# Four more modulation blocks of layer 2 summed on VectorE, in halves behind the first and second up step of each quarter

## The edit

Mod1 12 to 15 join mod2 0 to 11 on VectorE: 16 blocks in four sums, the first of them into the segment of mod1. Of the direct groups, those behind steps 17 and 23 (mod1 12 to 15, mod2 12 to 15) become one behind step 39 (mod2 12 to 15). One block of each quarter is summed in two halves, behind the first and the second pair of up steps, the others behind pairs of down steps of the first three quarters; the loads are issued in the order of the new list, and mod_rows, mod_columns and modulation for mod1 move to later steps.

```diff
-NEXT_MOD = {6 * n + 5: range(MOD_GAP + 4 * n, MOD_GAP + 4 * n + 4) for n in range(4)}
-SUM_BLOCKS = 12
+NEXT_MOD = {5: [("mod1", i) for i in range(4, 8)], 11: [("mod1", i) for i in range(8, 12)],
+            39: [("mod2", i) for i in range(12, 16)]}
+SUM_LIST = [("mod1", i) for i in range(12, 16)] + [("mod2", i) for i in range(12)]
+SUM_BLOCKS = len(SUM_LIST)
 SUM_PLACES = 3
-SUM_AFTER = {1: range(SUM_PLACES)}
-SUM_AFTER.update({16 * ((p - 3) // 4) + 2 * ((p - 3) % 4) + 17: range(p, p + 1) for p in range(SUM_PLACES, SUM_BLOCKS)})
-HOT_AFTER = {16 * n + 19: n for n in range(SUM_BLOCKS // 4)}
+SUM_STEPS = [16 * q + j for q in range(4) for j in (3, 9, 11, 13, 15)][0:SUM_BLOCKS]
+SUM_AFTER = {SUM_STEPS[p] + 4 if p else 1: p for p in range(SUM_BLOCKS)}
+HOT_AFTER = {SUM_STEPS[4 * m + 3] + 4: m for m in range(SUM_BLOCKS // 4)}
...
-                    for n in NEXT_MOD.get(j, ()) if later else ():
-                        mod(l + 1, *later[n])
-                    for p in SUM_AFTER.get(j, ()) if later else ():
+                    for name, i in NEXT_MOD.get(j, ()) if later else ():
+                        mod(l + 1, name, i)
+                    if later and j in SUM_AFTER:
+                        p = SUM_AFTER[j]
+                        name, i = SUM_LIST[p]
                         if p == 0:
                             sp.wait_ge(m_ready, (l + 1) * KT)
                         if p >= SUM_PLACES:
                             sp.wait_ge(block_summed, p - SUM_PLACES + 1)
-                        k0, c0 = (l + 1) * D + (p % 4) * 256, (p // 4 + 4) * 512
+                        k0, c0 = (l + 1) * D + (i % 4) * 256, (i // 4 + (4 if name == "mod2" else 0)) * 512
                         sp.dma_start(sum_w[p % SUM_PLACES].rearrange("p (k n) -> p k n", k=2),
                                      w_mod_r[k0:k0 + 256, c0:c0 + 512].rearrange("(k p) n -> p k n", p=P))\
                             .then_inc(sum_loaded[p % SUM_PLACES], 16)
...
-                def sum_products(n):
-
-                    dst = seg_ps[:, 1, :]
-                    pe.wait_ge(block_summed, 4 * n + 4)
+                def sum_products(m):
+
+                    name, i = SUM_LIST[4 * m]
+                    n = i // 4
+                    first = (name, i) == ("mod2", 0)
+                    dst = seg_ps[:, name == "mod2", :]
+                    pe.wait_ge(block_summed, 4 * m + 4)
                     for q in range(4):
-                        v, cols = (q % 2, slice(256 * (q // 2), 256 * (q // 2) + 256)) if n else (q % 2, slice(0, 512))
-                        row = hot[:, 31 - 4 * n - v:63 - 4 * n - v] if n or q < 2 else c4[:, 30:62]
-                        ins = nc.tensor.matmul(dst[32 * q:32 * q + 32, cols], row, mod_sum[:, v, cols], start=n == 0, stop=False,
+                        v, cols = (q % 2, slice(0, 512) if first else slice(256 * (q // 2), 256 * (q // 2) + 256))
+                        row = c4[:, 30:62] if first and q >= 2 else hot[:, 31 - 4 * n - v:63 - 4 * n - v]
+                        ins = nc.tensor.matmul(dst[32 * q:32 * q + 32, cols], row, mod_sum[:, v, cols], start=first, stop=False,
                                                skip_group_check=True)
                     ins.then_inc(sum_read, 1)
...
-                        for n in NEXT_MOD.get(16 * q + j, ()) if later else ():
-                            gemm_mod(l + 1, *later[n])
+                        for name, i in NEXT_MOD.get(16 * q + j, ()) if l + 1 < DEPTH else ():
+                            gemm_mod(l + 1, name, i)
                         if l + 1 < DEPTH and 16 * q + j in HOT_AFTER:
                             sum_products(HOT_AFTER[16 * q + j])
                         if l + 1 < DEPTH and (q, j) == (0, 3):
                             row_transposes(l + 1)
-                        if l + 1 < DEPTH and (q, j) == (1, 9):
+                        if l + 1 < DEPTH and (q, j) == (2, 1):
                             mod_columns(l + 1, 0)
...
-                    if of * 2 + part:
-                        done(name, (15, 31)[part], of=of)
+                    if of and part == 0:
+                        act.wait_ge(sum_read, 1)
+                        done("mod1", 11, of=of)
+                    elif part:
+                        done(name, 31, of=of)
                     else:
...
-                        if l + 1 < DEPTH and (q, b) == (1, 3):
-                            mod_rows(l + 1, 0)
...
                     for b in range(4):
+                        if l + 1 < DEPTH and (q, b) == (1, 3):
+                            mod_rows(l + 1, 0)
                         ahead("mlp", 16 * q + 8 + 2 * b + 1)
...
-                def sum_block(p):
+                def sum_block(p, halves=(0, 1)):
 
                     weights = sum_w[p % SUM_PLACES].rearrange("p (k n) -> p k n", k=2)
-                    dve.wait_ge(sum_loaded[p % SUM_PLACES], 16 * (p // SUM_PLACES + 1))
-                    if p == 0:
-                        dve.wait_ge(csil_ready, 1)
-                    elif p % 4 == 0:
-                        dve.wait_ge(sum_read, p // 4)
-                    for k in range(2):
+                    if 0 in halves:
+                        dve.wait_ge(sum_loaded[p % SUM_PLACES], 16 * (p // SUM_PLACES + 1))
+                        if p == 0:
+                            dve.wait_ge(csil_ready, 1)
+                        elif p % 4 == 0:
+                            dve.wait_ge(sum_read, p // 4)
+                    for k in halves:
                         a = 2 * (p % 4) + k
                         for v in range(2):
                             if a == 0:
@@ -2216,8 +2223,9 @@
                                                                      mod_sum[:, v, :], ALU.mult, ALU.add)
                         if k == 0:
                             link(ins)
-                    ins.then_inc(block_summed, 1)
-                    dve.wait_ge(block_summed, p + 1)
+                    if 1 in halves:
+                        ins.then_inc(block_summed, 1)
+                        dve.wait_ge(block_summed, p + 1)
...
+                        if l + 1 < DEPTH and b < 2:
+                            sum_block(SUM_STEPS.index(16 * q + 3), (b,))
                     for b in range(4):
-                        if l + 1 < DEPTH and (q, b) == (1, 2):
+                        if l + 1 < DEPTH and (q, b) == (2, 0):
                             modulation(l + 1, 0)
...
                         if l + 1 < DEPTH and q < 3:
-                            sum_block(4 * q + b)
```

More of the change, by code:

```diff
@@ L107, in unit_order @@
         out += run(l, "z", 8) + run(l, "gsb", 2, 2) + run(l, "so", 8) + run(l, "wo", 8)
-        mods = run(l + 1, "mod1", 16) + run(l + 1, "mod2", 4, SUM_BLOCKS) if l + 1 < DEPTH else []
-        out += mods[0:MOD_GAP]
+        out += run(l + 1, "mod1", MOD_GAP) if l + 1 < DEPTH else []
         for i in range(64):
-            out += run(l, "mlp", 1, i) + [mods[n] for n in NEXT_MOD.get(i, ()) if mods]
+            out += run(l, "mlp", 1, i) + [(l + 1,) + u for u in NEXT_MOD.get(i, ()) if l + 1 < DEPTH]
     return out
@@ L713, in _ @@
                             tall(l, name, 2 * b + kh, w, l * D + kh * 512, b * 256)
-                later = []
-                if l + 1 < DEPTH:
+                later = l + 1 < DEPTH
+                if later:
                     columns_in(l + 1)
                     params_in(l + 1)
-                    later = [("mod1", i) for i in range(16)] + [("mod2", i) for i in range(SUM_BLOCKS, 32 - MOD_START - LATE)]
-                    for name, i in later[0:MOD_GAP]:
-                        mod(l + 1, name, i)
+                    for i in range(MOD_GAP):
+                        mod(l + 1, "mod1", i)
                 for j in range(64):
@@ L1196, in _ @@
                         gemm_cm("wo", 2 * b + kh, bhi, blo, 4 * kh, kh == 0, kh == 1)
-                later = []
                 if l + 1 < DEPTH:
-                    later = [("mod1", i) for i in range(16)] + [("mod2", i) for i in range(SUM_BLOCKS, 32 - MOD_START - LATE)]
-                    for name, i in later[0:MOD_GAP]:
-                        gemm_mod(l + 1, name, i)
+                    for i in range(MOD_GAP):
+                        gemm_mod(l + 1, "mod1", i)
                 def out_transposes(k_range):
@@ L2250, in _ @@
                         if l + 1 < DEPTH and q < 3:
-                            sum_block(4 * q + b)
+                            sum_block(SUM_STEPS.index(16 * q + 8 + 2 * b + 1))
                         if l + 1 < DEPTH and q == 3:
```

## The program it belongs to

```python
def modulation(cvec, w_mod, b_mod):
    m = (jax.nn.silu(cvec) @ w_mod + b_mod)[..., None, :]
    return jnp.split(m, MOD_CHUNKS, axis=-1)

def layer(x, cvec, p, ctx):
    sh1, sc1, g1, sh2, sc2, g2 = modulation(cvec, p['w_mod'], p['b_mod'])
    h = rmsnorm(x, p['norm1_g']) * (1.0 + sc1) + sh1
    mix, ctx_tensors = token_mixers(h, p, ctx)
    x = x + g1 * mix
    h = rmsnorm(x, p['norm2_g']) * (1.0 + sc2) + sh2
    x = x + g2 * (jnp.square(jax.nn.relu(h @ p['w_mlp1'])) @ p['w_mlp2'])
    return x, ctx_tensors
```

## Baseline

| what | value |
|---|---|
| median of 3 runs | 1421.28 us (1419.25 to 1423.43) |
| the profiled execution | 1420.89 us, span 1419.0 us |
| TensorE busy | 1399.3 us (99%) |
| VectorE busy | 926.5 us (65%) |
| ScalarE busy | 670.0 us (47%) |
| chain that ended last, by engine | PE 92%, DVE 4%, ACT 2%, DMA 1% |
| split on VectorE, L1699 (wlo) | x288, mean 1233 ns |
| load into sum_w (arena_g from in_w_mod), issue to landing | x13, median 5.0 us |

### Profiler output for the unedited kernel

One profiled execution on the slowest core, in us unless ns is written; L12 is line 12 of the kernel. 1 busy time (PEld: TensorE's weight loads), 2 busy tenths in 40 slices (PEclk: granted clock), 3 DMA queues, 4 the chain that ended last, 5 costly groups with the idle time before them and its releaser, 6 DMA issues.

```text
span 1419.0 us, 20852 instructions
## 1 busy us (share of the span) xinstructions
PE 1399.3 (99%) x8177; PEld 1298.2 (91%) x8177; DVE 926.5 (65%) x1531; ACT 670.0 (47%) x1249; POOL 117.9 (8%) x102
## 2 busy tenths in 40 slices
PE   6999999999999999999999999999999999999998
PEld 3988888888899999999989998899889999999998
DVE  6676666775566675767666876678746675656563
ACT  4746555353645424252536565454445453435252
POOL 0000203320001000000010111051200100000000
PEclk9999999999999999999999999999999999999999
DMA  9665427765347667744435442356343443443431
GB/s 363 195 221 159 145 76 241 219 197 175 115 130 233 203 231 262 244 158 150 124 98 178 115 118 74 90 171 200 106 146 106 128 125 119 130 123 122 131 119 46
DMA packets 191192, 222.97 MB, mean 157 GB/s; under 512 B 11262, under 2 KB 156790, under 8 KB 191094
## 3 DMA queue, kind: packets, MB, share of 16 engines
q1 hardware_dynamic: 191094, 221.64, 49.6%
HBM read 217.58 MB, written 4.03 MB: 156 GB/s over the span
## 4 chain that ended last, share of the span: by engine, by line
PE 92%; DVE 4%; ACT 2%; DMA 1%; issue 1%; SPq 0%; ACTq 0%; DVEq 0%
PE bank L798 24%; PE bank L799 24%; PE bank L800 24%; PE bank L818 2%; PE bank L819 2%; PE bank L820 2%; DVE tb L1857 2%; PE bank L842 1%; PE seg_ps L1006 1%; PE y_ps L1027 1%; PE y_ps L1017 1%; DMA dts<-in_w_mod_dram 1%; PE seg_ps L1090 1%; PE y_ps L1090 1%; PE seg_ps L842 1%
## 5 line engine op out<-in xcount | busy, mean ns | idle before, releaser
L1699 DVE TENSOR_TENSOR wlo<-raw,whi 128x1024 fp32r<-128x1024 f32 (+1 forms) x288 | 352.8, 1233 | 205.8 <-ACT whi L1261 204.1
L798 PE MATMUL bank<-ahi,whi 128*128 128x384 f32 (+1 forms) x1280 | 444.3, 347 | 0.9 <-DVE wlo L1699 0.9
L1261 ACT CAST whi<-raw 128x1024 fp32r<-128x1024 f32 (+1 forms) x288 | 296.0, 1035 | 301.6 <-PE bank L800 208.6
L799 PE MATMUL bank<-alo,whi 128*128 128x384 f32 (+1 forms) x1280 | 432.9, 338 | 0.0
L800 PE MATMUL bank<-ahi,wlo 128*128 128x384 f32 (+1 forms) x1280 | 432.8, 338 | 0.0
L798 PE MATMUL bank<-bhi,whi 128*128 128x384 f32 x768 | 264.1, 344 | 0.0
L798 PEld LDWEIGHTS bank<-ahi,whi 128*128 128x128 f32 x1280 | 241.2, 188 | 20.0 <-issue 16.7
L799 PE MATMUL bank<-blo,whi 128*128 128x384 f32 x768 | 259.4, 338 | 0.0
L800 PE MATMUL bank<-bhi,wlo 128*128 128x384 f32 x768 | 259.3, 338 | 0.0
L799 PEld LDWEIGHTS bank<-alo,whi 128*128 128x128 f32 x1280 | 241.4, 189 | 3.5 <-issue 2.9
L800 PEld LDWEIGHTS bank<-ahi,wlo 128*128 128x128 f32 x1280 | 241.1, 188 | 0.0
(11 more groups left out here) (295 smaller groups left out, 1443.5 us busy)
## 6 DMA issues: line engine op xcount, KB each, us to landing
raw<-in_w_mlp_dram SPq DMA_DIRECT2D x128, 512.0 KB, 3.6
raw<-in_w_in_dram SPq DMA_DIRECT2D x104, 512.0 KB, 4.0
raw<-in_w_mod_dram SPq DMA_DIRECT2D x64, 512.0 KB, 6.1
raw<-in_w_ssd_o_dram SPq DMA_DIRECT2D x16, 512.0 KB, 3.4
raw<-in_w_out_dram SPq DMA_DIRECT2D x16, 512.0 KB, 3.4
arena_g<-in_w_mod_dram SPq DMA_DIRECT2D x13, 512.0 KB, 5.0
arena_s<-in_w_mod_dram SPq DMA_DIRECT2D x12, 512.0 KB, 6.5
ahead_rows<-acs_rows SPq DMA_DIRECT2D x12, 512.0 KB, 5.7
```

What stands on the lines that cost most here:

```text
L798: nc.tensor.matmul(dst, uh[:, k, tm_cols(m)], hi[k0 + k], start=first and k == 0, stop=False)
L799: nc.tensor.matmul(dst, uh[:, k, tm_cols(m)], lo[k0 + k], start=False, stop=False)
L1261: nc.scalar.copy(dst, src).then_inc(hi_ready, 1)
L1699: nc.vector.tensor_tensor(rest, full, top.bitcast(F32), ALU.subtract).then_inc(lo_ready, 1)
```

## A guess before measuring

TensorE was taken as never free, so only matmuls removed from it and late arrivals of VectorE count. Terms: -1.28 + 1.7 + 0.3 = +0.7 us, so 1422.0 us, range 1418.8 to 1425.5.

## Measured

About level: a run takes 0.48% more time than it did.

| | median of 7 executions (lowest to highest) | ratio to before, 95% interval |
|---|---|---|
| before | 1421.28 us (1419.25 to 1423.43) | |
| changed | 1427.25 us (1425.54 to 1431.68) | 1.0048 (1.0037 to 1.0059) |

The kernel is slower by about half a per cent; 1422.0 us was forecast, with 1425.5 us as the upper end of the range. The profiled execution took 1425.65 us with a span of 1423.9 us, so its span is 4.9 us above the one of before, and it is one of the quickest of its kernel. The mean granted clock lay between 0.994 and 0.999 in the seven executions; the profiled one of before had 1.0.

The account below looks back on a forecast made before the run.

Parts of the forecast that it names:

- One direct group less and one more product of a sum: On TensorE: four direct modulation blocks removed, 1.92 us, one more product of a sum added, 0.64 us; gain 1.28 us.
- The direct group moved to step 39 costs what it cost at step 23.: On TensorE: moving the group of direct modulation blocks from step 23 to step 39 leaves its cost unchanged.
- The direct group at step 39 should cover VectorE's backlog in the third quarter: Third quarter: the group at step 39 covers the wait for VectorE's last up pair; no added time was counted.
- VectorE should stand still for two steps before each new sum: Behind steps 15, 29 and 43, VectorE waits two steps until TensorE reads the previous sum, behind 17, 31 and 45.
- 1.7 us forecast at step 25: Second quarter: VectorE finishes the last up pair about 31.2 us after restarting, TensorE wants it at 29.5; wait about 1.7 us.
- Late loads in the first quarter: Second and third blocks' loads start only when steps 9 and 11 end; VectorE waits some 6 us each, TensorE loses about 0.3.
- The named strongest way to a slower end: Late loads and backlog reach TensorE in all four quarters, some 2 us each, giving about 1428 us.

## Afterwards

### Why the prediction was wrong

The main cause of the slower time is one load that was issued late: that of the modulation block which VectorE sums in halves in the third quarter. The four loads of the direct group (the blocks that go through the ring straight to TensorE) stood ahead of it in the same queue, and each of them had to wait for a place in the ring, until steps 32 to 35 had ended. So it went out at 610.1 us, 3.4 us after VectorE was already at the block it belongs to, which is wanted behind step 33. VectorE waited 8.3 us, TensorE ran out of split weights and stopped for 4.0 us, and then its clock was at 1.2 instead of 2.4 GHz for about 3.4 us, another 1.55 us. With this one load issued ahead of the direct group and nothing else changed, the kernel took 1420.78 us instead of 1427.25 us, at 0.9996 (0.9988 to 1.0005) of the time before.

Point by point:

- One direct group less and one more product of a sum should save TensorE 1.28 us. Right: with the late load and VectorE's standstills both taken away, the stretch that the change touches, from the last step ahead of the MLP of layer 1 to the first products of layer 2, took 289.37 us against 290.60, 1.23 less.
- "The direct group moved to step 39 costs what it cost at step 23." This is the step that failed. Its matmuls did cost the same (1.92 us), but its loads did not: behind unit 39 they took 14 us to be issued, and a load of another consumer stood behind them, needed six steps before step 39. When the loads of the first quarter could start was worked out in the prediction, from the ends of the steps that free the ring places ahead of them in the queue; for the third quarter it was not, and the same working gives a start behind step 35 for a block wanted behind step 33.
- The direct group at step 39 should cover VectorE's backlog in the third quarter, so that TensorE need not wait at step 41. TensorE did not wait there, but the cover was not what spared it: with the late load put ahead of the group and nothing else changed, VectorE had the last hidden rows at 629.8 us, 3.3 us before TensorE began step 41 at 633.1, and the group takes 1.9. And the cover's own loads did the damage.
- VectorE should stand still for two steps before each new sum, until TensorE has read the sum before. Right, 8.4, 8.8 and 8.4 us. Its price was mis-sized: 1.7 us forecast at step 25, 0.73 us measured there, and 0.76 and 0.87 us as the differences of two pairs of kernels with and without the standstills (with the late load, and without it). VectorE needed 30.2 us from its restart to the last up pair (530.53 to 560.76), where the prediction had added up 31.2; the 29.5 us after which TensorE wants it were right. The standstills were not the main cause: with them taken away and the late load kept, the kernel took 1428.18 us.
- Late loads in the first quarter should cost TensorE 0.3 us. VectorE did wait 4.1 and 2.4 us for them, not some 6 us each, and TensorE lost nothing up to step 17: the changed kernel is 0.4 us ahead of the one before at the start of the stretch (446.33 against 446.72 us), and still at the addition behind step 17 (529.75 against 530.15).
- The named strongest way to a slower end, late loads and backlog in all four quarters, gave about 1428 us. The time was near the truth by luck; the way was not, for one load in one quarter did it.

The sum as it should have been: -1.28 + 0.8 + 4.0 + 1.55 = +5.1 us, with 0.8 for the standstill out of the three measured values, and the stretch grew by 5.21 us. The medians differ by 6.0 us. The rest, under 1 us, lies between the profiled execution and the others: its mean granted clock was 0.998 at 1425.65 us, theirs went down to 0.994 at 1431.7 us, and the lower the clock, the longer the time but for one pair. So the clock was down for longer in the slower ones; where, and whether the change has a part in it, is not shown.

That the clock falls to half after TensorE has stood idle is what the Trainium skill says in "TensorE: Matmul & The Clock Gate", section "HAM oscillation — how this bites in real kernels": after a wait for data the next work starts throttled. The trace agrees that the clock is at its lower level behind a stop (matmuls 0.32 us apart, 0.176 before it), and here the wait was for VectorE. It differs in the start: the next work did not start throttled, for the first matmuls after the stop ran at 2.4 GHz, and the clock fell 0.8 us after TensorE had gone on. That the wait sits in the issuing queue and not in the transfer is what "DMA: Bandwidth & Descriptors" of the Trainium skill says, section "Anatomy of one DMA — SWDGE (gpsimd) path": the DMA engines do not wait on semaphores, a semaphore wait happens on the issuing sequencer. The section is about loads that GpSimd issues; here SyncE issues them, and the trace agrees: the late load landed 4.9 us after its issue, against 4.5 us when it was issued early; it was late because of when it was issued.

### What to carry to other kernels

When a group of loads is moved to a later step, look at what stands behind it in the same queue, not only at its matmuls: each load that waits for a place holds back every later one, also one whose place has long been free. For every load in the new order set three times side by side, when its turn in the queue comes, when its place is free, and when its first consumer is there. A stop of TensorE costs more than its length when the clock falls behind it; here 4.0 us became 5.55.

### What the runs showed of the hardware

In the changed kernel the clock did not fall during the stop: from 616 to 618 us it was granted in full, and the first matmuls after the stop still ran 0.18 us apart. It fell at about 618.5 us, 0.8 us after TensorE had gone on, and came back at about 621.9 us, with TensorE busy all the while. With the products of the sums two steps earlier and the late load kept, a stop of the same length was followed by the fall only 1.3 us after TensorE had gone on (matmuls 0.32 us apart from 619.1 to 622.4 us). So the loss stands in a stretch where TensorE looks fully busy. The changed kernel's stop of 0.73 us at step 25 left the clock at 2.4 GHz. A short stop does not always: at 999.4 us both of these kernels go on after a wait of 1.2 and 1.1 us for VectorE; the clock of the first stayed at 2.4 GHz, that of the second fell to 1.2 GHz from about 1001.4 to 1004.8 us, and it took about 1.5 us longer from layer 2's first products to its end. The changed kernel's profiled execution had one more fall, from about 21.2 to 24.6 us, long before the stretch that the change touches; it was not late at the start of that stretch (446.33 against 446.72 us). These are single executions, so it is not shown how often this happens.
